# Expert 3's gate matrix outside the ring, the overflow table later, spectrum products ahead of a convolution

**Profile.** One profiled execution on the slowest core, in us unless ns is written; L12 is line 12 of the kernel. 1 busy time (PEld: TensorE's weight loads), 2 busy tenths in 40 slices (PEclk: granted clock), 3 DMA queues, 4 the chain that ended last, 5 costly groups with the idle time before them and its releaser, 6 DMA issues.

```text
span 1105.8 us, 19262 instructions
## 1 busy us (share of the span) xinstructions
PE 958.3 (87%) x8112; PEld 647.0 (59%) x8112; DVE 489.1 (44%) x1232; ACT 235.3 (21%) x475; POOL 4.7 (0%) x11
## 2 busy tenths in 40 slices
PE   7999999999999999999998988867766677776666
PEld 6986558764489999544685555434433344443433
DVE  4892926653385565557238464312222222221222
ACT  2016113351121111002111032312122221122122
POOL 0100000000000000000000000000000000000000
PEclk9999999989999999999999989978888888888888
DMA  9744432013344444745006468999999999999996
GB/s 367 277 153 153 152 122 110 1 57 132 134 152 153 153 167 191 291 152 197 32 1 276 161 257 374 426 430 428 428 428 428 428 429 429 427 428 428 429 429 264
DMA packets 25965, 289.58 MB, mean 262 GB/s; under 512 B 2968, under 2 KB 4601, under 8 KB 7993
## 3 DMA queue, kind: packets, MB, share of 16 engines
q1 hardware_dynamic: 25912, 288.83, 64.1%
HBM read 287.77 MB, written 1.05 MB: 261 GB/s over the span
## 4 chain that ended last, share of the span: by engine, by line
PE 58%; DMA 30%; DVE 6%; issue 3%; ACT 1%; SPq 1%; ACTq 0%; DVEq 0%
DMA sb_ring<-w_exp 30%; PE ps L1107 11%; PE ps L406 7%; PE ps L743 6%; PE ps L1145 6%; PE ps L705 4%; PE ps L1199 3%; PE ps L1039 3%; PE ps L1008 2%; PE ps L1093 1%; PE ps L732 1%; PE ps L1209 1%; PE ps L1183 1%; PE ps L930 1%; DMA sb_ring<-w_in 1%
## 5 line engine op out<-in xcount | busy, mean ns | idle before, releaser
L406 PE MATMUL ps<-sb_ring,sb_own 128*32 128x256 f32 x1984 | 160.9, 495 | 112.7 <-DMA sb_ring<-w_exp 112.1
L406 PEld LDWEIGHTS ps<-sb_ring,sb_own 128*32 128x32 f32 x1984 | 89.9, 141 | 183.1 <-issue 166.9
L2469 DVE TENSOR_TENSOR sb_own<-sb_own,ps 128x128 f32<-128x128 f32 x32 | 9.2, 288 | 321.0 <-ACT sb_own L1656 321.0
L1107 PE MATMUL ps<-sb_nsa,sb_ring 128*128 128x128 f32 x640 | 74.7, 275 | 0.0
L1107 PEld LDWEIGHTS ps<-sb_nsa,sb_ring 128*128 128x128 f32 x640 | 73.1, 192 | 0.0
L426 PE MATMUL ps<-sb_ring,sb_own 128*32 128x256 f32 (+1 forms) x1024 | 61.8, 383 | 6.3 <-DVE sb_own L2469 5.3
L705 PE MATMUL ps<-sb_ring,sb_hT 128*128 128x512 f32 (+1 forms) x160 | 63.6, 555 | 0.0
L1667 ACT ACTIVATE sb_own<-ps 128x256 f32<-128x256 f32 x32 | 12.3, 385 | 219.8 <-PE ps L406 219.8
L1107 PE MATMUL ps<-sb_hT,sb_ring 128*128 128x128 f32 x480 | 56.9, 275 | 0.0
L1107 PEld LDWEIGHTS ps<-sb_hT,sb_ring 128*128 128x128 f32 x480 | 55.3, 192 | 0.1
L426 PEld LDWEIGHTS ps<-sb_ring,sb_own 128*32 128x32 f32 x1024 | 30.9, 111 | 33.2 <-issue 12.4
(11 more groups left out here) (532 smaller groups left out, 1453.8 us busy)
## 6 DMA issues: line engine op xcount, KB each, us to landing
sb_ring<-w_exp SPq DMA_DIRECT2D x91, 2048.0 KB, 22.1
sb_ring<-w_in SPq DMA_DIRECT2D x13, 2048.0 KB, 7.9
sb_ring<-w_gu SPq DMA_DIRECT2D x11, 2048.0 KB, 7.9
sb_ring<-w_dn SPq DMA_DIRECT2D x10, 1024.0 KB, 6.6
sb_ring<-w_out SPq DMA_DIRECT2D x4, 2048.0 KB, 8.0
sb_ring<-w_branch SPq DMA_DIRECT2D x2, 2048.0 KB, 8.0
sb_ring<-w_in SPq DMA_DIRECT2D x2, 1024.0 KB, 8.2
sb_ring<-cmp_w SPq DMA_DIRECT2D x1, 2048.0 KB, 8.0
```

The lines of the kernel that those rows point to most:

```text
L406: m = pe.matmul(ps[group(j), 2, 0:256], hgT[:, k, :], w[j // 2][k][:, (j % 2) * 256:(j % 2 + 1) * 256], start=(k == 0), stop=(k == KT - 1))
L1107: m = pe.matmul(out[:, i, :], w[:, k, i * P:(i + 1) * P], h[:, k, :], start=start and i == 0 and k == 0, stop=(k == KT // 2 - 1), skip_gro ...
```

**Timings so far.**

| | before |
|---|---|
| median of 3 runs | 1110.99 us (1109.92 to 1111.61) |
| the profiled execution | 1107.76 us, span of its profile 1105.8 us |
| TensorE busy | 958.3 us (87% of the span) |
| VectorE busy | 489.1 us (44%) |
| ScalarE busy | 235.3 us (21%) |
| DMA | 289.58 MB, 262 GB/s over the span |
| mean granted TensorE clock | 0.936 |

**Task.**

```python
def hyena_mixer(...):            # proj = h @ w_in, three parts after the short convolution: x0, x1, v
    u = short_conv_centred(u, conv_w, conv_b)
    ...
    z = x1 * v
    z = bidirectional_long_conv(z, h_fwd, h_bwd) + z * f_bias.astype(jnp.float32)
    return x0 * z

def hierarchical_moe(...):
    ...
    def expert_block(args):
        e, rows_tok, rows_w = args
        xb = tok[rows_tok]
        a = xb @ w_gate[e]                      # 1024 x 512
        u = xb @ w_up[e]                        # 1024 x 512
        y = (jax.nn.silu(a) * u) @ w_down[e]    # 512 x 1024
        return (y * rows_w[:, None].astype(y.dtype)).astype(tok.dtype)
    ...
```

**Patch.** It has three parts. Expert 3's gate matrix is loaded into tiles that are free by then (EXTRA_GATE) instead of a ring slot, and expert 5's gate takes that slot's turn; for this four small tiles become one (`misc`) and the constant squares change their order. `places_beyond` runs after expert 0's vector work. `short_conv(0, NHT)` runs after the spectrum products.

```diff
--- before.py
+++ after.py
@@ -54,11 +54,10 @@
 TWO_PI_LO = TWO_PI - TWO_PI_HI - TWO_PI_MID
 
 
-(IDENT, CUM, SAME, STRICT, LEVEL0) = range(5)
+IDENT, ONES, RANK, CUM, STRICT, LEVEL0 = range(6)
 N_LEVEL = 6
-ONES = LEVEL0 + N_LEVEL
-DFT_C, DFT_S, CAUSAL, RANK = range(ONES + 1, ONES + 5)
-N_SQ = RANK + 1
+DFT_C, DFT_S, CAUSAL, SAME = range(LEVEL0 + N_LEVEL, LEVEL0 + N_LEVEL + 4)
+N_SQ = SAME + 1
 
 C_MIX, C_FFN, C_N1, C_N2, C_MIXG = 0, 8, 16, 24, 32
 C_CONV = 40
@@ -164,7 +163,8 @@
         silu_z = sb("silu_z", NB, 512)
         nsa = sb("nsa", NB, N_HEADS64, NSA_D)
         merge = sb("merge", NB, 2, D)
-        ctl = sb("ctl", NB, 32)
+        misc = sb("misc", 1024)
+        ctl = misc[:, 0:64].rearrange("p (b n) -> p b n", b=NB)
         small = sb("small", 512)
 
 
@@ -204,10 +204,10 @@
         ident = sq(IDENT)
 
 
-        rope = sb("rope", 2, NB, N_HEADS64, ROPE_HALF)
-        vis = sb("vis", 2, NB, CMP_STRIDE)
-        cmp_w2 = sb("cmp_w2", 2, NSA_D)
-        soft = sb("soft", 96)
+        rope = misc[:, 64:704].rearrange("p (i b h d) -> p i b h d", i=2, b=NB, h=N_HEADS64)
+        vis = misc[:, 704:768].rearrange("p (i b n) -> p i b n", i=2, b=NB)
+        cmp_w2 = misc[:, 768:896].rearrange("p (s d) -> p s d", s=2)
+        soft = misc[:, 896:992]
 
         nqT = unit[0].rearrange("p (r t) -> p r t", t=T)
         nkT = unit[1][:, 0:512].rearrange("p (s t) -> p s t", t=T)
@@ -369,6 +369,10 @@
         SPARE = ([nsa_flat[:, k * DE:(k + 1) * DE] for k in range(5)] + [raw_flat[:, 1556 + k * DE:1556 + (k + 1) * DE] for k in range(3)],
                  [m_unit[1][:, 0:DE], m_unit[1][:, DE:], m_unit[3][:, 0:DE], m_unit[3][:, DE:], gatedT_flat[:, 0:DE], gatedT_flat[:, DE:],
                   silu_z[:, 0, :], silu_z[:, 1, :]])
+        squares_flat = squares.rearrange("p n t -> p (n t)")
+        GATE_HOMES = [misc, rows[:, R_FIN1:R_FIN1 + D], squares_flat[:, CUM * P:(CUM + 8) * P], squares_flat[:, (CUM + 8) * P:N_SQ * P], own[:, 2, BANK:]]
+        EXTRA_GATE = [home[:, n * DE:(n + 1) * DE] for home in GATE_HOMES for n in range(home.shape[1] // DE)]
+        EXTRA_ITEM = 3
         SPARE_DOWN = [hT_flat[:, k * BANK:(k + 1) * BANK] for k in range(4)] + [own[:, 0, BANK:], own[:, 1, BANK:], own[:, 3, 0:BANK], own[:, 5, BANK:]]
 
         def gate_up_tiles(slots):
@@ -616,9 +620,17 @@
             load_spare(0, 0, 5, nsa_flat[:, 0:5 * DE])
             load_spare(0, 5, 8, raw_flat[:, 1556:1556 + 3 * DE])
             load_spare(1, 4, 6, gatedT_flat)
+            gate = dram["w_exp"][EXTRA_ITEM].rearrange("p i n -> p (i n)")
+            sp.wait_ge(sig("o_nsa_ready"), 1)
+            sp.wait_ge(sig("x3_step"), 4)
+            sp.wait_ge(sig("four2_made"), since("four2_made", 1))
+            for n in range(3):
+                sp.dma_start(GATE_HOMES[n], gate[:, 2 * n * DE:2 * (n + 1) * DE]).then_inc(sig("extra_loaded"), 16)
             sp.wait_ge(sig("hy_normed"), since("hy_normed", 4))
             load_spare(1, 0, 2, m_unit[1])
             load_spare(1, 2, 4, m_unit[3])
+            for n in range(3, 5):
+                sp.dma_start(GATE_HOMES[n], gate[:, (n + 3) * DE:(n + 4) * DE]).then_inc(sig("extra_loaded"), 16)
             sp.wait_ge(sig("out2_made"), since("out2_made", 2))
             load_part(1, 1, 1, ITEM_SLOTS[1][1])
             load_part(1, 1, 2, ITEM_SLOTS[1][2])
@@ -631,11 +643,17 @@
             sp.wait_ge(sig("item_gu_made"), 1)
             load_part(0, 4, 2, ITEM_SLOTS[0][2])
             load_part(0, 4, 0, ITEM_SLOTS[0][0])
-            load_item(1, 3)
+            sp.wait_ge(sig("item_gu_made"), 2)
+            load_item(1, EXTRA_ITEM, (1,))
+            load_part(1, EXTRA_ITEM + 2, 0, ITEM_SLOTS[1][0])
+            load_item(1, EXTRA_ITEM, (2,))
             load_item(0, 4, (1,))
-            with sp.Fori(0, (N_EXP - 6) // 2) as i:
+            sp.wait_ge(sig("item_gu_made"), 4)
+            load_item(1, EXTRA_ITEM + 2, (1, 2))
+            load_item(0, 6)
+            with sp.Fori(0, (N_EXP - 8) // 2) as i:
                 for k in range(2):
-                    load_item(1 - k, 2 * i + 5 + k)
+                    load_item(1 - k, 2 * i + 7 + k)
 
             last = dram["w_exp"][N_EXP - 1].rearrange("p i n -> p (i n)")
             load_item(1, N_EXP - 1, (0,))
@@ -1351,7 +1369,8 @@
 
                 turn = half if par == 0 else half + 1
                 down_turn = half - 1 if par == 0 else half + 1
-                item(par, n, gate_up_tiles(ITEM_SLOTS[par]), [(f"item{par}_{k}_loaded", 16 * turn) for k in range(2)],
+                gate_turn = turn if par == 0 or isinstance(half, int) else half
+                item(par, n, gate_up_tiles(ITEM_SLOTS[par]), [(f"item{par}_0_loaded", 16 * gate_turn), (f"item{par}_1_loaded", 16 * turn)],
                      ITEM_SLOTS[par][2], (f"item{par}_2_loaded", 16 * down_turn))
 
             def last_item(par, n):
@@ -1360,7 +1379,7 @@
                     to_tokens(1 - par, n - 1, b)
                 pe.wait_ge(sig("hg_ready"), n + 1)
                 turn_picks(par, 0, 0).then_inc(sig("last_picks_turned"), 1)
-                pe.wait_ge(sig(f"item{par}_0_loaded"), 16 * (n // 2 + 1))
+                pe.wait_ge(sig(f"item{par}_0_loaded"), 16 * (n // 2))
                 w = gate_up_tiles(ITEM_SLOTS[par])
                 for i in range(4):
                     pe.wait_ge(sig(f"last_up{i}_loaded"), 16)
@@ -1382,7 +1401,8 @@
                  ("first_down_loaded", 16), first=True)
             ring_item(1, 1, 0)
             item(0, SPARE_ITEM, SPARE, [("spare_loaded", 96)], None, ("spare_down_loaded", 80))
-            ring_item(1, 3, 1)
+            item(1, EXTRA_ITEM, [EXTRA_GATE, gate_up_tiles(ITEM_SLOTS[1])[1]], [("extra_loaded", 16 * len(GATE_HOMES)), ("item1_1_loaded", 32)],
+                 ITEM_SLOTS[1][2], ("item1_2_loaded", 32))
             with pe.Fori(0, N_EXP // 2 - 3) as i:
                 for par in range(2):
                     ring_item(par, 2 * i + 4 + par, i + 2)
@@ -2326,8 +2346,6 @@
             dve.wait_ge(sig("fo_root"), since("fo_root", 1))
             head_norms(y_fo, root_fo, C_MIXG + NHT).then_inc(sig("fo_normed"), 1)
             hyena_out(5)
-            dve.wait_ge(sig("u2_out"), 6)
-            short_conv(0, NHT)
 
             dve.wait_ge(sig("z_turned"), since("z_turned", 2))
             for ct in range(NHT):
@@ -2348,6 +2366,8 @@
                 else:
                     link(ins)
 
+            dve.wait_ge(sig("u2_out"), 6)
+            short_conv(0, NHT)
             dve.wait_ge(sig("conv_made"), since("conv_made", 1))
             for ct in range(NHT):
                 ins = dve.scalar_tensor_tensor(y_hy[:, ct, :], ps[:, ct // 2, (ct % 2) * T:(ct % 2 + 1) * T], filt_norm[:, ct:ct + 1],
@@ -2505,11 +2525,13 @@
             dve.wait_ge(sig("picked"), 1)
             item_rows_out(0)
             item_picks(dve, pick_link, 1).then_inc(sig("picked"), 1)
+            item_vector(0, 0)
             places_beyond()
-            with dve.Fori(0, N_EXP // 2 - 1) as i:
-                pick_link.n = i * (2 * PICK_LINKS) + 2 * PICK_LINKS
+            item_vector(1, 1)
+            with dve.Fori(0, N_EXP // 2 - 2) as i:
+                pick_link.n = i * (2 * PICK_LINKS) + 4 * PICK_LINKS
                 for par in range(2):
-                    item_vector(par, 2 * i + par)
+                    item_vector(par, 2 * i + 2 + par)
             item_vector(0, N_EXP - 2, picks=False)
 
             def part_out(i):
```

**Forecast.** The prediction took the stream of expert matrices (428 GB/s) to bound the kernel from 710 us to the end. 1111.0 - 2.8 (start) - 3.3 (hole) - 4.9 (volume) + 0.3 gave 1100.3 us, 1097.5 to 1103.5 in 8 of 10 cases.

**After the run.** New time over old: 0.9882, so faster.

| | before | after |
|---|---|---|
| median of 4 runs | 1110.58 us (1109.92 to 1111.61) | 1097.78 us (1096.18 to 1099.48) |
| ratio after / before | | 0.9882, 95% interval 0.9865 to 0.9898 |
| the profiled execution | 1107.76 us, span 1105.8 us | 1098.24 us, span 1096.3 us |
| mean granted TensorE clock | 0.936 | 0.945 |
| DMA | 289.58 MB | 289.58 MB |

The kernel is 12.8 us faster by the medians and 13.1 us by the ratio (15.0 to 11.3). It cuts both profiles at the same instructions.

A forecast was written before the change was run, and what follows sets the result against it.

The forecast's parts named there:

- The convolution behind the spectrum products: Mixer: spectrum products end near 603 us, TensorE's inverse transform no longer waits, and all that follows moves up 2.8 us.
- The volume: Expert stream: expert 3's gate, 2.10 MB, loads while the queue is idle, taking 4.9 us out at 428 GB/s.
- The rival, a stream that waits for a slot under the new order: Expert stream: waits for a slot's release, loses a whole expert's load (14.7 us), giving 1115 us; chance of slower 0.03.
- The hole: Expert stream before expert 3's loads: moving the table releases them 3.6 us sooner; 3.3 us counted back.
- Expert 1's vector work meeting the moved table: Experts: item 1's activation can now meet the overflow table; 0.3 us added to the time.
- the sum: Whole kernel: 1111.0 - 2.8 - 3.3 - 4.9 = 1100.0 us, plus 0.3 us for item 1's activation.

The follow-up runs named there:

- the six other kernels: Against the kernel before: convolution alone 1106.95 us, table alone 1105.56, gate alone 1104.67, all but the convolution 1100.36, all but the table 1101.59, all three 1097.78.

**Why the prediction named the three gains and fell short in their sum.**

The main cause of the measured gain is in the stream of expert matrices, which bounds the kernel at 428 GB/s: 8.5 of the 13.2 us that the profiles show, start-up left aside, come from 2.10 MB loaded earlier, outside that stream, and from a hole in it that closed when the overflow table moved. The forecast was 1100.3 us in a range of 1097.5 to 1103.5; the kernel took 1097.78 us, at its low edge (the ratio, applied to the median of before, gives 1097.5).

- **The convolution behind the spectrum products: 2.8 us forecast, 2.9 measured.** The forecast let the inverse transform start as soon as TensorE's mixing products are through. In every profile with the old order TensorE waits 2.75 to 2.77 us ahead of the inverse transform, in every one with the new order not at all; that stretch is 9.8 us long in the first and 6.87 in the second. Alone this move gave 3.2 us (1.7 to 4.9 by its interval).
- **The volume: 4.9 us forecast, 4.7 to 5.0 measured.** The forecast took expert 3's gate matrix, 2.10 MB, out of the stream at 428 GB/s. With expert 3's gate alone outside the ring the time from expert 0's products to the end fell by 4.2 us, in a profile in which the release of expert 3's loads came 0.8 us later than before; 5.0 together. That kernel took 5.2 us less. In two pairs of kernels that differ by this part alone and have the release at the same place, the same stretch is 5.0 and 4.7 us shorter. The rival, a stream that waits for a slot under the new order, did not show: the rate stays at 428 GB/s.
- **The hole: 3.3 us forecast, 3.4 to 4.2 measured, and its mechanism was half told.** The volume's 4.9 us leave 3.6 of the 8.5. The forecast moved the release of expert 3's loads up by the 3.6 us that TensorE idled less. It came 5.25 us earlier (11.9 us after the start of expert 0's products instead of 17.1). The idle time had a second price: behind 4.66 us of it TensorE ran at 1.2 GHz, and the down product took 3.56 us; behind 1.05 us it ran at 2.4 GHz and took 1.93. Every profile with the old order of the table shows the slow product (3.51 to 3.64 us), every one with the new order the fast one. The hole was only 3.8 us deep (138 GB/s over 4.5 us and 353 over the next 4.5, beside 428), so no more than that could be gained there; 4.1 and 4.2 us were measured where the gate was outside the ring and the release came at 17.5 and 17.9 us. The forecast counted 3.3 of it and gave no reason for the rest. With the table put back alone, the changed kernel took 1101.59 us, 3.8 more.
- **Expert 1's vector work meeting the moved table: 0.3 us forecast, no cost seen.** It waits 1.75 us for the table, and the stream has loads queued meanwhile (422 GB/s from 670.0 to 674.5 us).
- **The step that failed: the sum took TensorE's durations from the kernel before as they stood.** The forecast carried the whole way from the inverse transform to expert 0's products over unchanged. It was 50.16 us before and 48.41 after: the 32 router products took 4.08 us before and 3.66 after, and eight residual products of the routing took 6.29 us at a granted clock of 0.54 before and 3.70 us at 1.00 after, and the ranks of the routing wait for them. The sum has no term for these 1.75 us. With it and with the hole at 3.6 the sum is 2.9 + 1.75 + 3.6 + 4.9 = 13.2 us, beside 12.8 us by the medians and 13.1 by the ratio; without it, it is 11.4 us. That the difference stands in the profiles is shown; that the change brings it is not.

What makes the clock fall in the routing is open. Both profiles of the kernel before have it, none of the profiles of the six other kernels has it. The pause of 2.8 us alone does not bring it, as three of the six still have that pause; as none of the three without the pause has the fall, a part in it is not excluded. It does not hang on the table's order: the kernel with that move alone differs from the kernel before only behind the routing, and its profile lacks the fall. That speaks for a fall that comes and goes between executions, as does a stretch which no edit touches: from 200 to 250 us the granted clock is 0.93 in five profiles and 0.97 in three. The Trainium skill, "TensorE: Matmul & The Clock Gate", Part 1, calls the point at which the clock rises when work starts "run-variable". For the rise behind expert 0's down product this trace agrees: the 64 products that follow it took 3.64 to 4.42 us in the five profiles in which that product was slow. The mean clock of whole executions does not decide on the fall: it is 0.936 in both profiles with the fall and 0.936 to 0.939 in the 29 other executions of the kernel before that were measured beside the variants, and their times do not sort by it (median 1111.2 us at 0.936, 1111.3 at 0.938 and above). The medians of the three parts alone add up to 16.5 us, 3.7 more than the 12.8 of all together, as if the same 1.75 us were in each of them; by the ratios they add up to 13.0, beside 13.1, as if they were not. If the fall is chance, the 1.75 us are luck of the profiled executions, and the 1.4 us by which 12.8 exceeds 11.4 have no cause that a run shows.

The two profiled executions differ by 9.5 us only, because the one of after reached the mixing products 3.7 us later. Nothing ties that to the change: two profiles of the kernel before differ by 2.5 us in the same stretch, the profile of the changed kernel without the table's move has 597.64 us, and nearly all of the difference arises in the first 20 us. There the first 32 products on weights from the ring start 1.05 us later in the profile of after and take 9.55 us instead of 7.14, without idle time; why they were slower is open.

**What to carry to other kernels.**

Where a stream of loads bounds a stage, look for the moment at which its queue first runs dry and follow the release of the next load back: here a table of 6.8 us (659.8 to 666.6 in the profile before) that nobody waited for stood in front of it, and moving it was worth 3.4 to 4.2 us, beside the 4.7 to 5.0 us of 2.1 MB less to load. Idle time of TensorE of some microseconds is to be priced with the slower products behind it (here 1.6 us on top of 3.6 us of idle time), and with a look at what caps the gain. Before a time is carried over from the profile before, look at the clock at which it was measured: 6.29 us of residual products were 3.70 us at full clock. Parts that act on different stretches are best checked by cutting each profile at the same instructions; the medians of whole runs mix them with a start-up that varied by 3.7 us here.

**What the runs showed of the hardware.**

- The fall of the granted clock in the routing was there in both profiles of one program and in none of the profiles of six others, with the same 32 router products ahead of it. In the kernel before these took 4.08 us and ended at a clock of 0.50; in the changed kernel 3.66 us at 1.00. TensorE did not idle before the fall: in the second profile of the kernel before it was busy without a gap from 643.13 us, and the clock went from 1.00 to 0.55 in the window from 646 to 647 us.
- The same group of 64 gate and up products of expert 1, at the end of the slow stretch, took 3.64, 3.64, 3.94, 4.42 and 4.03 us in the five profiles with the idle time of 4.65 us in front, and 3.66 in the three without it. The moment at which the clock came back varied, and in the kernels with the hole the stretch from expert 0's products to the end grew with it: 448.22 us at 3.64, 448.53 at 3.94; with the gate outside the ring 443.79 at 4.03, 444.05 at 4.42.
- The first 32 products on weights from the ring took 7.14 us in three profiles and 8.6 to 9.6 in the five others, with the same loads ahead of them, issued in the same order, and no idle time between them.
